# Six of eight quads by seven products in gate/up pairs 1 to 8, with ten units of low parts a pair made on GpSimd

## The chip, the cores and the metric

The kernel runs on one core of a Trainium2 chip. The core has five engines that run their own instruction queues side by side and meet at semaphores: TensorE (PE, matmuls into PSUM), VectorE (DVE), ScalarE (ACT), GpSimd (POOL) and SyncE (SP, which issues most DMAs). The metric is the device time of one execution in microseconds; lower is better.

## The reference, cut to what matters

Two layers of an encoder trunk over 256 tokens with a width of 2048, in float32. The change is in the feed-forward part of each layer:

```python
h = rmsnorm(x, norm_ffn[l])                                   # (256, 2048)
x = x + (jax.nn.silu(h @ w_gate[l]) * (h @ w_up[l])) @ w_down[l]   # D_FF = 5632
```

In front of it stand the input projection, differential attention, a short gated convolution and the output projection; a final RMSNorm ends the program.

## The kernel before

**Two-part numbers.** Every float32 product is made from three matmuls in a rounded 32-bit format. A weight unit (2 contraction tiles of 128 x 512 columns, 128x1024 in a partition) lands by DMA in `raw`; ACT copies it, rounded, to `whi` (the high part); then another engine subtracts, `wlo = raw - whi` (the low part); PE multiplies high by high, high by low and low by high. There are four places in `raw` (each two units) and five in `whi`/`wlo` (`NSPLIT`): ACT may write the high part of split n when PE has taken split n - 5. Low parts are made by DVE (`split`, L1184, and `split_quad`, L1191) and, for two units in most gate/up pairs, by POOL (`split`, L693).

**Gate/up.** The weights of gate and up are laid side by side in 22 blocks of 512 columns, taken in 11 pairs (left and right block) a layer. Of a pair's 16 units, eight positions in the contraction dimension with a left and a right unit each, some positions are done plainly: `plain(left, k)` and `plain(right, k)`, 12 matmuls each (L1861 to L1863). The others are *quads*: the 2 x 2 blocks of one position (two contraction tiles, left and right) are multiplied with the tokens' 2 x 2 blocks by seven products instead of eight, 21 matmuls (`product`, L1873 to L1875). A quad needs sums of weight blocks. One is made by DMA: POOL issues `add_b` (L687), a load that adds to what lies in `raw`, after the first load of that block has landed. The others are made in place by DVE: `first_sum` (L1199, 128x512) and `other_sums` (L1206, 128x1024). Then there are four splits in a quad: numbers 0 (1024 wide) and 1 (512 wide) are the first parts, which need no sums; 2 and 3 (1024 wide) are the second parts, which need them. Sums of the tokens' blocks ("forms") are made once a layer in the output projection's last blocks, in batches of two quads (`form_sums`, `form_high`, `form_low`).

At a pair's end ACT copies one sum (`sum_out`), DVE folds the seven-product sums into `gate_up` (`gu_fold`, L1281 to L1285) and adds the plain products (`gates_ups`, L1295), both with an operand in PSUM. In the next pair's first units ACT takes SiLU, DVE makes the hidden products (`hidden_products`, L1558, both operands in SBUF), PE turns them (`turn_hidden`, four transposes a block, L2039), ACT and DVE write them to `hidden` (`hidden_out`, `hidden_low`, L1563).

**Orders.** Each engine's order of work is written out by hand and the program is a fixed list: a `Plan` numbers the splits, loads and places in the order in which PE takes them, and each engine's function for a pair (`gu_four` for pairs 1 to 9, `gu_two` for the last) follows it. In pairs 1 to 9 positions 0 to 3 are quads and 4 to 7 are plain; the plain units stand between the quads. POOL makes the low parts of the two units of position 4 behind a wait for the sum copy of the pair before:

```python
pool.wait_ge(sum_copied, prior.number + 1)
for blk in pair.blocks:
    split(blk, POOL_UNIT)
```

SP loads in an order of its own (`load_four`), each load behind the wait that its place is free (`place_free`: the last split of what lay there is made).

## Time and profile before

| what | value |
|---|---|
| time, median of 3 runs | 2156.43 us (2156.18 to 2156.74) |
| span of the profiled execution, first to last instruction | 2155.3 us, some 1.1 us below the median |
| PE busy | 2144.2 us, 99% |
| DVE busy | 1771.7 us, 82% |
| ACT busy | 1218.7 us, 57% |
| POOL busy | 314.5 us, 15% |
| granted clock of TensorE, mean | 0.999 of full |

The profile shows one execution. The runs' times hold what lies around the span as well. A duration in it is that of one instruction from its start to its end, and instructions of one engine overlap a little, so a run of equal instructions takes less than the sum of their durations. A busy share over the whole program is a mean over stages; the adds at the ends of gate/up pairs (L1295), for one, lie between 425.6 and 1918.9 us, with the down projection of layer 0 and the front of layer 1 among them.

### The profile page before, as it was taken

What the parts mean: (1) busy time and instruction counts of PE and PEld (TensorE: products, weight loads), DVE (VectorE), ACT (ScalarE), POOL (GpSimd) and SP (SyncE); (2) the same over time, 40 slices, a digit from 0 to 9 for tenths busy, and PEclk for the clock granted to TensorE, in tenths of its full rate; (3) what the DMA queues carried; (4) which work ended last, traced back from release to release, by engine and by line L of the source; (5) the groups of instructions that cost most, each with busy time, mean ns of one, the idle gap of its engine ahead of it and who ended that gap; (6) DMA issues with size and microseconds to landing.
All of it is one profiled execution on the core that took longest, in us unless ns stands there. A gap on an engine that the chain in (4) does not pass through costs nothing.

```text
span 2155.3 us, 27924 instructions
## 1 busy us (share of the span) xinstructions
PE 2144.2 (99%) x10397; PEld 1794.4 (83%) x10397; DVE 1771.7 (82%) x2143; ACT 1218.7 (57%) x1714; POOL 314.5 (15%) x310
## 2 busy tenths in 40 slices
PE   9999999999999999999999999999999999999998
PEld 7888888888888888888888888888888888888886
DVE  5776676899899988999866666768998998988997
ACT  6454455666566555556554555546665665655564
POOL 0031120211221110000001211201112112100010
PEclk9999999999999999999999999999999999999999
DMA  9654445777777776767766444557777777756685
GB/s 349 203 183 176 176 157 189 212 218 223 246 217 229 227 229 205 227 216 221 246 200 217 171 161 157 176 194 212 218 229 232 219 222 244 221 198 219 219 240 181
DMA packets 152872, 456.81 MB, mean 212 GB/s; under 512 B 17440, under 2 KB 18080, under 8 KB 152352
## 3 DMA queue, kind: packets, MB, share of 16 engines
q1 hardware_dynamic: 132624, 416.41, 55.5%
q0 software_dynamic: 18816, 35.66, 9.8%
q10 hardware_dynamic: 1296, 2.94, 0.4%
q8 instruction: 83, 1.36, 0.2%
q14 instruction: 53, 0.43, 0.1%
HBM read 448.65 MB, written 2.10 MB: 209 GB/s over the span
## 4 chain that ended last, share of the span: by engine, by line
PE 97%; DVE 1%; ACT 1%; DMA 1%; POOL 0%; issue 0%; ACTq 0%; SPq 0%; DVEq 0%
PE bank L1861 16%; PE bank L1863 16%; PE bank L1862 16%; PE bank L1835 14%; PE bank L1875 9%; PE bank L1874 9%; PE bank L1873 9%; PE bank L1838 7%; PE bank L2039 1%; PE bank L1998 1%; PE bank L2021 1%; PE bank L1977 0%; DMA raw<-w_gu_dram 0%; POOL o_rms L675 0%; DVE wlo L1191 0%; PE bank L2007 0%
## 5 line engine op out<-in xcount | busy, mean ns | idle before, releaser
L761 ACT ACTIVATE whi<-raw 128x1024 fp32r<-128x1024 f32 x540 | 553.9, 1056 | 195.2 <-PE bank L1863 137.4
L1184 DVE TENSOR_TENSOR wlo<-raw,whi 128x1024 fp32r<-128x1024 f32 x504 | 606.9, 1229 | 65.9 <-ACT whi L761 64.9
L767 ACT ACTIVATE whi<-raw 128x1024 fp32r<-128x1024 f32 x480 | 430.0, 944 | 241.7 <-DVE raw L1206 139.6
L1191 DVE TENSOR_TENSOR wlo<-raw,whi 128x1024 fp32r<-128x1024 f32 x480 | 501.0, 1084 | 49.7 <-ACT whi L767 46.4
L1835 PE MATMUL bank<-xg,whi 128*128 128x512 f32 x1280 | 406.9, 399 | 1.0 <-DVE wlo L1440 1.0
L1861 PE MATMUL bank<-whi,xg 128*128 128x512 f32 x864 | 339.3, 393 | 0.5 <-DVE wlo L1184 0.5
L1863 PE MATMUL bank<-whi,xg 128*128 128x512 f32 x864 | 336.7, 390 | 0.0
L1862 PE MATMUL bank<-wlo,xg 128*128 128x512 f32 x864 | 336.5, 389 | 0.0
L1838 PEld LDWEIGHTS bank<-xg,wlo 128*128 128x128 f32 x1280 | 240.5, 188 | 56.9
L1838 PE MATMUL bank<-xg,wlo 128*128 128x256 f32 x1280 | 252.0, 278 | 0.0
L1835 PEld LDWEIGHTS bank<-xg,whi 128*128 128x128 f32 x1280 | 195.0, 189 | 3.3 <-DVE xg L1434 1.4
L1861 PEld LDWEIGHTS bank<-whi,xg 128*128 128x128 f32 x864 | 162.3, 188 | 34.8 <-DVE wlo L1184 1.6
L1863 PEld LDWEIGHTS bank<-whi,xg 128*128 128x128 f32 x864 | 162.2, 188 | 33.9
L1862 PEld LDWEIGHTS bank<-wlo,xg 128*128 128x128 f32 x864 | 162.3, 188 | 32.6
L687 POOL DMA_DIRECT2D raw<-w_gu_dram x84 | 72.6, 864 | 747.6 <-DMA raw<-w_gu_dram 747.6
L1861 PE MATMUL bank<-whi,hidden 128*128 128x512 f32 x416 | 162.5, 391 | 0.0
L1863 PE MATMUL bank<-whi,hidden 128*128 128x512 f32 x416 | 161.9, 389 | 0.0
L1862 PE MATMUL bank<-wlo,hidden 128*128 128x512 f32 x416 | 161.9, 389 | 0.0
L1206 DVE TENSOR_TENSOR raw<-raw 128x1024 f32<-128x1024 f32 x120 | 145.9, 1215 | 0.9
L1873 PE MATMUL bank<-whi,form_hi_gu 128*128 128x512 f32 x336 | 130.7, 389 | 0.0
L1875 PE MATMUL bank<-whi,form_lo_gu 128*128 128x512 f32 x336 | 130.7, 389 | 0.0
L1874 PE MATMUL bank<-wlo,form_hi_gu 128*128 128x512 f32 x336 | 130.7, 389 | 0.0
(161 smaller groups left out, 3050.7 us busy)
## 6 DMA issues: line engine op xcount, KB each, us to landing
raw<-w_gu_dram SPq DMA_DIRECT2D x268, 512.0 KB, 4.9
raw<-w_in_dram SPq DMA_DIRECT2D x188, 512.0 KB, 4.5
raw<-w_down_dram SPq DMA_DIRECT2D x140, 512.0 KB, 5.4
raw<-w_gu_dram SPq DMA_DIRECT2D x168, 256.0 KB, 4.2
raw<-w_out_dram SPq DMA_DIRECT2D x64, 512.0 KB, 4.4
raw<-w_gu_dram POOLq DMA_DIRECT2D x84, 256.0 KB, 5.7
raw<-w_down_dram SPq DMA_DIRECT2D x72, 256.0 KB, 4.7
raw<-w_down_dram POOLq DMA_DIRECT2D x36, 256.0 KB, 6.1
```

The lines of the kernel that those rows point to most:

```text
L761: act.activation(whi[:, blk.slot(k)], raw[:, slot, half * UNIT_KT:(half + 1) * UNIT_KT, :], ACT.Copy).then_inc(hi_ready, 1)
L767: act.activation(whi[:, quad.slot(n), 0:tiles.stop - tiles.start], raw[:, quad.raw(), tiles, :], ACT.Copy).then_inc(hi_ready, 1)
L1184: dve.tensor_tensor(wlo[:, blk.slot(k)], raw[:, slot, half * UNIT_KT:(half + 1) * UNIT_KT, :], lo_bits(whi[:, blk.slot(k)]), ALU.subtract) ...
L1191: dve.tensor_tensor(wlo[:, quad.slot(n), into], raw[:, quad.raw(), tiles, :], lo_bits(whi[:, quad.slot(n), into]), ALU.subtract).then_inc( ...
L1835: pe.matmul(b[j][:], whi[:, blk.slot(k), i, w[j]], moving[:, kt, :], start=(kt == 0), stop=False, skip_group_check=True)
L1838: done = pe.matmul(b[j][:, 0:S], wlo[:, blk.slot(k), i, w[j]], moving[:, kt, 0:S], start=False, stop=final, skip_group_check=True)
L1861: pe.matmul(b[:], x_hi, w_hi, start=(n == UNIT_KT * blk.first_unit), stop=False)
L1862: pe.matmul(b[:], x_hi, w_lo, start=False, stop=False)
L1863: done = pe.matmul(b[:], x_lo, w_hi, start=False, stop=final)
L1873: pe.matmul(into[:], x_hi, w_hi, start=start, stop=False)
L1874: pe.matmul(into[:], x_hi, w_lo, start=False, stop=False)
L1875: return pe.matmul(into[:], x_lo, w_hi, start=False, stop=stop)
```

## The change

In pairs 1 to 8 of both layers (`GU_SIXS`) positions 0 to 5 become quads and only 6 and 7 stay plain; pair 9 keeps the old form, and so do the first and the last. In the new order (`GU_SIX_ORDER`) no plain unit stands between the quads: the two units of position 6 begin the pair, those of position 7 end it, and quads follow each other. POOL makes ten low parts a pair (`GU_SIX_POOL`): the four plain units, split 0 of quad 1 and split 3 of quads 0 to 4; DVE makes the others. POOL's old wait for the sum copy isn't in the new pairs. The forms get a third batch a layer, for quads 4 and 5, and an address for it; a load now waits for the last split of its place on DVE's count and on POOL's. SP loads the new pairs in the order of the pair itself.

```diff
 
-GU_SEVENS = 4
+GU_SEVENS = 6
 DOWN_SEVENS = 10
...
-GU_FOURS = range(1, NGU // 2 - 1)
+GU_SIX_ORDER = [("left", 6), ("right", 6), ("first", 0), ("first", 1), ("second", 0), ("first", 2), ("second", 1),
+                ("first", 3), ("second", 2), ("first", 4), ("second", 3), ("first", 5), ("second", 4), ("second", 5),
+                ("left", 7), ("right", 7)]
+GU_SIX_POOL = {("left", 6), ("right", 6), ("first", 1), ("second", 0), ("second", 1), ("second", 2), ("second", 3),
+               ("second", 4), ("left", 7), ("right", 7)}
+GU_SIXS = range(1, NGU // 2 - 2)
+GU_FOURS = range(NGU // 2 - 2, NGU // 2 - 1)
...
-            if part in ("first", "second"):
+            if part == "first":
+                q.split += [plan.split_unit(q.loads, by_pool=(part, k) in by_pool), plan.split_unit(q.loads)]
+            elif part == "second":
                 q = self.quads[k]
-                q.split += [plan.split_unit(q.loads), plan.split_unit(q.loads)]
+                q.split += [plan.split_unit(q.loads), plan.split_unit(q.loads, by_pool=(part, k) in by_pool)]
             else:
-                plan.unit(blocks[part == "right"], k, by_pool=self.fours and not self.first and k == POOL_UNIT)
+                plan.unit(blocks[part == "right"], k, by_pool=(part, k) in by_pool or
+                          self.fours and not self.first and k == POOL_UNIT)
...
-            load.last = n
+            load.last["pool" if by_pool else "dve"] = n
...
-               "gu": [(shared_end - 4 * FORM, shared_end - 2 * FORM, 2), (shared_end - 8 * FORM, shared_end - 6 * FORM, 2)]}
+               "gu": [(shared_end - 4 * FORM, shared_end - 2 * FORM, 2), (shared_end - 8 * FORM, shared_end - 6 * FORM, 2),
+                      (shared_end - 12 * FORM, shared_end - 10 * FORM, 2)]}
...
             def place_free(loading):
-                for n in sorted({prior.last for prior in loading.before}):
+                for n in sorted({n for prior in loading.before for n in prior.last.values()}):
                     wait_for_split(sp, n)
...
+
+            def split_quad(quad, n, tiles):
+                pool.wait_ge(hi_ready, quad.split[n] + 1)
+                pool.tensor_tensor(wlo[:, quad.slot(n)], raw[:, quad.raw(), tiles, :], lo_bits(whi[:, quad.slot(n)]),
+                                   ALU.subtract).then_inc(pool_weights_ready, 1)
+
+            def gu_six(pair):
+                left, right = pair.blocks
+                q0, q1, q2, q3, q4, q5 = (pair.quads[k] for k in range(6))
+                add_b(q0)
+                split(left, 6)
+                add_b(q1)
+                split(right, 6)
+                add_b(q2)
+                split_quad(q1, 0, slice(0, 2))
+                add_b(q3)
+                split_quad(q0, 3, slice(0, 2))
+                split_quad(q1, 3, slice(0, 2))
+                add_b(q4)
+                split_quad(q2, 3, slice(0, 2))
+                add_b(q5)
+                split_quad(q3, 3, slice(0, 2))
+                split_quad(q4, 3, slice(0, 2))
+                split(left, 7)
+                split(right, 7)
...
                 add_b(pair.quads[3])
+                for p in GU_SIXS:
+                    gu_six(plan.pairs[layer, "gu", p])
...
+                left, right = pair.blocks
+                q0, q1, q2, q3, q4, q5 = (pair.quads[k] for k in range(6))
+                before = [b.i for b in prior.blocks]
+                split(left, 6, 7)
+                split(right, 6, 7)
+                silu(prior.layer, before[0], 0)
+                silu(prior.layer, before[0], 1)
+                act.wait_ge(raw_landed[q0.raw()][0], q0.landed())
+                split_quad(q0, 0, slice(0, 2))
+                silu(prior.layer, before[1], 0)
+                silu(prior.layer, before[1], 1)
+                act.wait_ge(raw_landed[q0.raw()][1], q0.landed())
+                split_quad(q0, 1, slice(2, 3))
+                act.wait_ge(raw_landed[q1.raw()][0], q1.landed())
+                split_quad(q1, 0, slice(0, 2))
+                hidden_out(prior.layer, before[0])
+                act.wait_ge(raw_landed[q1.raw()][1], q1.landed())
+                split_quad(q1, 1, slice(2, 3))
+                hidden_out(prior.layer, before[1])
+                second_parts(q0)
+                first_parts(q2)
+                second_parts(q1)
+                first_parts(q3)
+                second_parts(q2)
+                first_parts(q4)
+                second_parts(q3)
+                first_parts(q5)
+                second_parts(q4)
+                second_parts(q5)
+                split(left, 7, 8)
+                split(right, 7, 8)
+                sum_out(pair)
...
+                if name == "gu":
+                    dve.wait_ge(xg_ready, (2 * layer + 1) * KT + tiles.stop)
...
+            def gu_six(pair, prior):
+                left, right = pair.blocks
+                q0, q1, q2, q3, q4, q5 = (pair.quads[k] for k in range(6))
+                layer, before = prior.layer, [b.i for b in prior.blocks]
+                gates_ups(prior, 0, 1)
+                gates_ups(prior, 1, 0)
+                gates_ups(prior, 1, 1)
+                hidden_products(layer, before[0], 0)
+                hidden_products(layer, before[0], 1)
+                split_quad(q0, 0, slice(0, 2))
+                hidden_products(layer, before[1], 0)
+                hidden_products(layer, before[1], 1)
+                split_quad(q0, 1, slice(2, 3))
+                hidden_low(layer, before[0])
+                first_sum(q0)
+                split_quad(q1, 1, slice(2, 3))
+                other_sums(q0)
+                hidden_low(layer, before[1])
+                first_sum(q1)
+                split_quad(q0, 2, slice(2, 4))
+                other_sums(q1)
+                first_parts(q2)
+                first_sum(q2)
+                split_quad(q1, 2, slice(2, 4))
+                other_sums(q2)
+                first_parts(q3)
+                first_sum(q3)
+                split_quad(q2, 2, slice(2, 4))
+                other_sums(q3)
+                first_parts(q4)
+                split_quad(q3, 2, slice(2, 4))
+                first_sum(q4)
+                other_sums(q4)
+                first_parts(q5)
+                first_sum(q5)
+                split_quad(q4, 2, slice(2, 4))
+                other_sums(q5)
+                second_parts(q5)
+                gu_fold(pair)
+                gates_ups(pair, 0, 0)
...
+            def gu_six(pair):
+                left, right = pair.blocks
+                q0, q1, q2, q3, q4, q5 = (pair.quads[k] for k in range(6))
+                plain(left, 6)
+                turn_hidden(pair.layer, 2 * pair.i - 2)
+                plain(right, 6)
+                turn_hidden(pair.layer, 2 * pair.i - 1)
+                first_products(q0)
+                first_products(q1)
+                second_products(q0)
+                first_products(q2)
+                second_products(q1)
+                first_products(q3)
+                second_products(q2)
+                first_products(q4)
+                second_products(q3)
+                first_products(q5)
+                second_products(q4)
+                second_products(q5)
+                plain(left, 7)
+                plain(right, 7)
```

## Rows read from the trace of the kernel before

**Rows 1.** The page's head and its busy time by engine, share, instructions.

```profile
span 2155.3 us, 27924 instructions
...
PE 2144.2 (99%) x10397; PEld 1794.4 (83%) x10397; DVE 1771.7 (82%) x2143; ACT 1218.7 (57%) x1714; POOL 314.5 (15%) x310
```

**Rows 2.** The page's chain that ended last, by engine.

```profile
PE 97%; DVE 1%; ACT 1%; DMA 1%; POOL 0%; issue 0%; ACTq 0%; SPq 0%; DVEq 0%
```

**Rows 3.** One pair: length; busy PE, PEld, DVE, ACT, POOL; clock, DMA, GB/s.

```profile
673.20:714.95 41.75, 41.75 (x189) 34.58 (x188) 38.24 (x43) 25.48 (x32) 8.19 (x6) 1.00 0.74 226
```

**Rows 4.** Timeline of PE: start, length, line, operands; 21 matmuls from first to last row.

```profile
649.42 0.39 PE L1873 MATMUL bank<-whi,form_hi_gu 128*128 128x512 f32 x1
...
654.18 0.39 PE L1861 MATMUL bank<-whi,xg 128*128 128x512 f32 x1
```

**Rows 5.** Timeline of DVE in one pair: start, length, instruction, count.

```profile
708.57 2.36 DVE L1191 TENSOR_TENSOR wlo<-raw,whi 128x1024 fp32r<-128x1024 f32 x2 [1.18 <-ACT whi L767]
...
715.12 0.69 DVE L1281 TENSOR_TENSOR gate_up<-gate_up,bank 128x512 f32<-128x512 f32 x1 [1.92 <-ACT gate_up L818]
...
717.82 1.89 DVE L1295 TENSOR_TENSOR gate_up<-bank,gate_up 128x512 f32<-128x512 f32 x3
...
720.53 1.11 DVE L1558 SCALAR_TENSOR_TENSOR ev<-gate_up,rms_tok,ev 128x256 f32<-128x256 f32 x2
...
723.50 0.68 DVE L1191 TENSOR_TENSOR wlo<-raw,whi 128x512 fp32r<-128x512 f32 x1
```

**Rows 6.** Timeline of POOL: its two splits in the same pair.

```profile
716.18 4.79 POOL L693 TENSOR_TENSOR wlo<-raw,whi 128x1024 fp32r<-128x1024 f32 x2 [4.13 <-ACT whi L761]
```

**Rows 7.** Single lines: count, shortest/median/longest ns, first and last start.

```profile
L693 POOL TENSOR_TENSOR wlo<-raw,whi x36: 2398/2404/2417, 424.0 to 1832.6; 128x1024 fp32r<-128x1024 f32 x36
...
L669 POOL TENSOR_TENSOR q_lo<-q_scaled,q_hi x16: 740/1594/1640, 115.9 to 1327.9; 128x256 fp32r<-128x256 f32 x16
...
L687 POOL DMA_DIRECT2D raw<-w_gu_dram x84: 832/862/934, 377.1 to 1880.5; - x84
...
L1184 DVE TENSOR_TENSOR wlo<-raw,whi x504: 1204/1217/1681, 16.1 to 2135.7; 128x1024 fp32r<-128x1024 f32 x168
...
L1285 DVE TENSOR_TENSOR gate_up<-bank,gate_up x22: 1223/1224/1225, 424.3 to 1910.1; 128x1024 f32<-128x1024 f32 x22
...
L1558 DVE SCALAR_TENSOR_TENSOR ev<-gate_up,rms_tok,ev x88: 468/474/718, 428.3 to 1921.0; 128x256 f32<-128x256 f32 x88
```

**Rows 8.** Timelines of POOL and DVE at 111 us.

```profile
111.39 1.52 POOL L665 TENSOR_TENSOR q_scaled<-qk,q_scale 128x256 f32<-128x256 f32 x1 [11.15 <-DVE qk L1420]
...
111.22 4.33 DVE L1184 TENSOR_TENSOR wlo<-raw,whi 128x1024 fp32r<-128x1024 f32 x3
```

**Rows 9.** Timelines of POOL and DVE at 156 us.

```profile
156.13 0.40 POOL L667 CAST k_hi<-qk 128x256 fp32r<-128x256 f32 x1
156.61 1.59 POOL L669 TENSOR_TENSOR q_lo<-q_scaled,q_hi 128x256 fp32r<-128x256 f32 x1
...
156.16 1.44 DVE L1184 TENSOR_TENSOR wlo<-raw,whi 128x1024 fp32r<-128x1024 f32 x1
```

**Rows 10.** Timelines of POOL and DVE at 277 us.

```profile
277.28 3.67 POOL L675 TENSOR_TENSOR o_rms<-o_ms,neg_half 128x2 f32<-128x2 f32 x1 [18.45 <-ACT o_ms L983]
...
278.05 2.35 DVE L1184 TENSOR_TENSOR wlo<-raw,whi 128x1024 fp32r<-128x1024 f32 x2
```

**Rows 11.** DMA issues (KB each, us to landing), and ScalarE's high parts of quads.

```profile
raw<-w_gu_dram SPq DMA_DIRECT2D x168, 256.0 KB, 4.2
raw<-w_gu_dram POOLq DMA_DIRECT2D x84, 256.0 KB, 5.7
...
L767 ACT ACTIVATE whi<-raw 128x1024 fp32r<-128x1024 f32 x360 | 362.3, 1052 | 224.0 <-DVE raw L1206 139.6 <-PE bank L1875 45.0 <-PE bank L1863 24.4
```

**Rows 12.** Longest waits of PE: us in total, times, longest.

```profile
PE bank L1968 <- DVE unused_squares L1595: 1.2, 1, 1.2
```

**Rows 13.** An output-projection block, columns as in rows 3.

```profile
312.00:336.00 24.00, 24.00 (x112) 19.95 (x111) 14.58 (x16) 11.26 (x17) 0.00 (x0) 1.00 0.63 214
```

## What the change is predicted to do

> **What bounds the kernel now.** I read the page's busy table, then the chain of work that ended last, then the window of one gate/up pair, then the timelines of the engines inside it. TensorE (PE) is busy 2144.2 of 2155.3 us [rows 1] and the chain is 97% PE [rows 2]. In one middle pair, from the seventh fold of layer 0 to the eighth, PE is busy for all 41.75 us; VectorE (DVE) is busy 38.24 and GpSimd (POOL) 8.19 [rows 3]. So PE sets the pace with only about 3.5 us of DVE idle time behind it. One matmul takes 0.2267 us, from start to start: 21 of them lie between 649.42 and 654.18 [rows 4]. A pair is 180 such matmuls, 40.81 us, and eight transposes in the remaining 0.94.
>
> **What the change takes off PE.** A quad done plainly is two units of 12 matmuls; by seven products it is 21. Two more quads a pair save 6 matmuls, 1.36 us, so PE alone needs 40.39 us a pair. Pairs 1 to 8 of two layers are 16 pairs: at most 21.8 us (1.0%) in all. That is kept only if every operand is there in time.
>
> **What it does to DVE.** Back to back, instructions overlap by 0.08 (two of 128x1024 take 2.36, one alone 1.22), so a 128x1024 costs 1.14, a 128x512 0.60 (0.68 less 0.08) and a 128x256 hidden product 0.40 (0.474 less 0.08) [rows 5, 7]. By these steps the pair before is 22 x 1.14 + 8 x 0.60 + 4 x 0.40 = 31.5 us on operands that both lie in SBUF (splits, sums of quads, hidden products), and 6.4 us on instructions with an operand in PSUM (the fold 2.7, four gates_ups 2.5, two hidden_low 1.2): 37.9, which the 38.24 of [rows 3] confirms. The new pair has 18 wide and 12 half ones and the same four products: 20.52 + 7.20 + 1.60 = 29.3, and the same 6.4. DVE alone gets 2.2 us lighter.
>
> **What it does to POOL.** Ten low parts a pair instead of two, at 2.40 us each [rows 6, 7], and six added-load issues of 0.86: 24.0 + 5.2 = 29.2 us. Taken alone, that fits into 40.4.
>
> **But the two engines don't work side by side on this kind of operand.** This is the term that decides. At 156 us POOL's q_lo takes 1.59 us, where its shortest takes 0.74: the DVE split that runs since 156.16 ends at 157.60, and q_lo ends 0.6 after it. That split itself takes 1.44 instead of 1.22, held by the POOL copy that started 0.03 us earlier [rows 7, 9]. At 111 us three DVE splits take 4.33 instead of 2 x 1.14 + 1.22 = 3.50, and the POOL instruction that starts beside the first, q_scaled, ends 0.47 after it (112.91 against 112.44) [rows 8]: POOL gets its turn between two splits, and DVE loses 0.83 / 2 = 0.41 to each of two such turns. A wide POOL split does the same: in the old pairs the two splits end at 720.97, and the first of the two hidden products that DVE starts at 720.53 takes 0.718 instead of 0.474 (0.718 + 0.40 is their 1.11); so it could begin only at 720.77, 0.20 before POOL's end [rows 5 to 7]. So a wide POOL split shuts out a DVE instruction with two SBUF operands for 2.40 - 0.20 = 2.20 us, and waits for one in turn. The old place of the two POOL splits avoids this: they wait for the sum copy and lie beneath the fold and gates_ups, whose PSUM operands aren't touched (the fold's wide step 1223 to 1225 ns in all 22, the POOL split 2398 to 2417 ns in all 36) [rows 7]. The change leaves that shelter: the splits of quads lie amid DVE's splits and sums.
>
> The Trainium skill, SBUF — State Buffer, section "Who interferes with whom", says the same against this change: a DVE instruction with two SBUF inputs and a GpSimd instruction that reads SBUF exclude each other, and whichever starts first keeps the access for its whole length. By that rule, at 2.40 a split, the sum of both is 29.3 + 24.0 = 53.3 us a pair; a rule that they share without loss would give PE's 40.4. The rows above agree with the first, though no row shows a DVE instruction meeting a wide POOL split at its start.
>
> **The new pair, step by step.** Lower bound: time of exclusive access, 29.3 + 10 x 2.20 = 51.3 us. In the run of quads one cycle (first parts of the next quad, its first sum, the low part of the third block, its other sums; POOL's fourth block) costs 3 x 1.14 + 2 x 0.60 + 2.20 = 6.8, against PE's 21 matmuls, 4.76: PE waits some 2 us in each quad. Behind PE there are five split places, so nobody runs ahead by more than a quad. To the 51.3 comes time in which no engine uses the access. Following the queues I find: POOL's two added-load issues after R7 and after L6 of the next pair, with 0.20 before each, while DVE has only PSUM work (2.1); DVE's two hidden_low while POOL's next split waits behind the added load of quad 3 (1.2); ScalarE's copy of quad 5's third block after its sums (1.05 [rows 11]). Together 4.4, so 55.7 us a pair. Of DVE's 6.4 us on PSUM the other 5.2 lie beneath POOL's splits of L7, R7 and L6. Against 41.75 that is +13.95, times 16 = +223 us.
>
> **Edits at nothing.** The added load of quad 3 stands in POOL's queue in front of quad 0's fourth block, and needs the place that R6's split frees: load 4.2 [rows 11], issue 0.86, split 2.40, 7.5 us, against 2.72 + 0.46 + 2.04 + 2.04 + 1.36 = 8.6 of PE work from R6 to that block. The cover is 1.1; a late R6 moves both ends, so nothing is added. Added loads land 5.7 after their issue [rows 11]; a POOL split that waits for its high part holds up the added load behind it, and so the first sum two quads later, 10 us and more on. Two more quads bring 0.5 MB more into a pair that moved 9.4 MB with the DMA engines 0.74 busy [rows 3]; a longer pair has room. The third batch of forms is five DVE steps, at most 1.22 each, and a copy, in an output-projection block where DVE is busy 14.58 of 24.00 [rows 13]; if that cover were gone, 2 x 6.1 at most. The new addresses, the waits on both engines' counts before a load and the wait on xg move no work. The last two pairs keep their forms.
>
> **The sum.** The span is 2155.3 and about 1.1 lies around it, against the median of 2156.43. 2156.4 + 223 = 2380 us.
>
> **Rivals.**
> - *As built for:* POOL's splits hide fully, and the pair falls to 40.4: 2156.4 - 21.8 = 2134.6. For it: each engine's own sum fits (35.7 and 29.2). Against it: all of [rows 7 to 9]. It decides where exclusive time is so short that 29.3 + 10h + 4.4 stays under 41.75, that is h below 0.8 us, where 2.20 was read. Chance 0.06.
> - *POOL gives way in part:* a wide split may take its operands in pieces, with DVE working between without loss; with h half as long the pair is 29.3 + 11.0 + 4.4 = 44.7, +47 us, 2204. Only the last 0.44 us of a wide split has been seen to hold DVE, which leaves it open. Chance 0.09, over 2150 to 2300.
> - *POOL misses turns:* at 277 us a tiny POOL instruction takes 3.67 while DVE's splits pass it at full pace [rows 10]. One more wide DVE step, 1.14, ahead of POOL in four of six quads gives 60.3 a pair and 2453. This is the upper end of my own case.
> - *PE's clock drops:* PE's longest wait in the old run is 1.2 us [rows 12] and the granted clock 1.00 [rows 3]; the new waits are about 2 us in every quad. At the lower level (1.2 instead of 2.4 GHz) the pair's PE work is 80.8; with half of it so, 60.6, +302, 2458; with all of it, 2781. No row speaks for it. Chance 0.10. The Trainium skill, TensorE: Matmul & The Clock Gate, section "HAM oscillation", warns that a loop that waits for its data in every step can fall back to the lower clock each time; no stretch of this trace shows that.
>
> **Numbers.** My case (exclusive access, clock kept) 0.75, between 51.3 a pair (2309) and 2453. Taking in the long end of "in part" and the short end of the clock, 2240 to 2490. 0.2% is 4.3 us, about what a measurement of this kernel tells from no change. Faster: 0.06 and a little of the part case, 0.07; same 0.02; slower 0.91.
>
> **What would show it.** After: 96 matmuls fewer; middle pairs of about 56 us; POOL's wide splits well over 2.40 (one waited DVE step more) and DVE's splits up to 3.4; PE idle at low parts by POOL and DVE, some 15 us a pair; clock 1.00. POOL's splits at 2.40 and DVE's at 1.22 amid the quads would prove me wrong, and so would pairs near 40.4.

## The result, and the profile after

The changed kernel takes 2407.55 us (median of four runs, 2406.98 to 2408.37) against 2156.59 of the kernel before on the same chip: a ratio of 1.1165, 95% interval 1.1149 to 1.1181. That is +251 us; +223 had been forecast. Over the 16 changed pairs it is (2407.55 - 2156.59) / 16 = 15.7 us each, so a mean pair takes 57.4 where it took 41.75.

The page of the changed kernel: head, busy time, the slices of TensorE's granted clock, the chain that ended last.

```profile
span 2406.2 us, 28176 instructions
...
PE 2219.1 (92%) x10301; PEld 1807.4 (75%) x10301; DVE 1996.7 (83%) x2153; ACT 1274.2 (53%) x1780; POOL 675.6 (28%) x470
...
PEclk9999999999998999999999999999889989999999
...
PE 71%; DVE 20%; issue 7%; ACT 1%; POOL 1%; DMA 0%; DVEq 0%; ACTq 0%
```

PE has lost the 96 matmuls and its hold on the end: the chain was 97% PE [rows 2] and is 71%, with 20% on DVE and 7% "issue", time in which an engine waited for nothing that the profile can name. The clock's slices, all 9 before, now have four 8s.

Windows of two middle pairs, from fold to fold; columns as in [rows 3].

```profile
649.89:708.15 58.26, 47.92 (x186) 36.70 (x186) 52.05 (x43) 28.84 (x36) 31.30 (x17) 0.91 0.60 176
708.15:765.70 57.55, 47.21 (x184) 36.10 (x183) 51.91 (x43) 28.70 (x36) 30.98 (x17) 0.91 0.59 169
```

DVE is busy 52 us a pair, though its own work has become lighter (38.24 in [rows 3]). This is the first thing to see: **an engine that another one shuts out doesn't look idle. Its instruction looks long.** Two timelines of the same pair show it, DVE's and then POOL's.

```profile
655.99 5.95 DVE L1678 SCALAR_TENSOR_TENSOR ev<-gate_up,rms_tok,ev 128x256 f32<-128x256 f32 x2
...
670.44 3.42 DVE L1283 TENSOR_TENSOR raw<-raw 128x1024 f32<-128x1024 f32 x1
...
676.12 3.40 DVE L1268 TENSOR_TENSOR wlo<-raw,whi 128x1024 fp32r<-128x1024 f32 x1
...
682.92 1.21 DVE L1268 TENSOR_TENSOR wlo<-raw,whi 128x1024 fp32r<-128x1024 f32 x1
684.05 3.43 DVE L1283 TENSOR_TENSOR raw<-raw 128x1024 f32<-128x1024 f32 x1
...
690.28 2.89 DVE L1276 TENSOR_TENSOR raw<-raw 128x512 f32<-128x512 f32 x1
...
696.75 3.40 DVE L1268 TENSOR_TENSOR wlo<-raw,whi 128x1024 fp32r<-128x1024 f32 x1
...
708.15 0.69 DVE L1360 TENSOR_TENSOR gate_up<-gate_up,bank 128x512 f32<-128x512 f32 x1 [3.34 <-ACT gate_up L858]
```

```profile
655.43 3.01 POOL L706 TENSOR_TENSOR wlo<-raw,whi 128x1024 fp32r<-128x1024 f32 x1
...
658.51 3.13 POOL L716 TENSOR_TENSOR wlo<-raw,whi 128x1024 fp32r<-128x1024 f32 x1
...
670.05 2.73 POOL L716 TENSOR_TENSOR wlo<-raw,whi 128x1024 fp32r<-128x1024 f32 x1 [7.49 <-ACT whi L807]
676.03 2.41 POOL L716 TENSOR_TENSOR wlo<-raw,whi 128x1024 fp32r<-128x1024 f32 x1 [3.25 <-ACT whi L807]
...
683.62 2.78 POOL L716 TENSOR_TENSOR wlo<-raw,whi 128x1024 fp32r<-128x1024 f32 x1 [4.37 <-ACT whi L807]
...
689.66 2.95 POOL L716 TENSOR_TENSOR wlo<-raw,whi 128x1024 fp32r<-128x1024 f32 x1 [2.44 <-ACT whi L807]
696.66 2.41 POOL L716 TENSOR_TENSOR wlo<-raw,whi 128x1024 fp32r<-128x1024 f32 x1 [4.05 <-ACT whi L807]
```

Five times between 670 and 701 us a wide DVE instruction, or a half one, lasts 2.2 us longer than it does alone, each time beside a POOL split. At 676.03 POOL is first: it takes 2.41 itself, and DVE's split of 676.12 takes 3.40. At 683.62 DVE still has a split under way, which ends at 684.13; POOL's takes 2.78, some 0.4 more than alone, and then DVE's sum of 684.05 takes 3.43. Single lines of the changed kernel, with shortest, median and longest ns, answer to [rows 7]:

```profile
L716 POOL TENSOR_TENSOR wlo<-raw,whi x96: 2397/2730/3461, 431.6 to 2068.0; 128x1024 fp32r<-128x1024 f32 x96
...
L1283 DVE TENSOR_TENSOR raw<-raw x152: 1209/1219/3436, 392.2 to 2366.9; 128x1024 f32<-128x1024 f32 x152
...
L1678 DVE SCALAR_TENSOR_TENSOR ev<-gate_up,rms_tok,ev x88: 471/476/5982, 428.0 to 2171.8; 128x256 f32<-128x256 f32 x88
...
L1364 DVE TENSOR_TENSOR gate_up<-bank,gate_up x22: 1224/1224/1227, 424.0 to 2160.9; 128x1024 f32<-128x1024 f32 x22
```

POOL's splits, 2398 to 2417 before, reach 3461; the two-SBUF sums of DVE reach 3436; the fold's wide step with an operand in PSUM (L1364) is 1224 to 1227, untouched as before. The first hidden products of a pair (L1678) reach 5982 where the longest was 718. PE's waits, which were 1.2 us at most [rows 12], are now:

```profile
PE bank L1996 <- DVE wlo L1268: 116.0, 76, 2.2
PE bank L2162 <- DVE ev L1678: 54.2, 14, 4.2
PE bank L1996 <- POOL wlo L716: 4.1, 14, 0.5
```

The totals are those of the whole execution. PE waits for DVE's low parts at most 2.2 us at a time, for DVE's hidden products 4.2, and for POOL's own low parts hardly at all: POOL is on time and makes DVE late.

### The profile page after: what moved, and what is told of

Read it like the earlier page. It is cut to its first block, busy times and chain, and to the rows that moved or that the text cites. A ratio compares the mean times of both kernels' runs of the same rounds, so it can differ in the third digit from the quotient of the medians.

```text
span 2406.2 us, 28176 instructions
## 1 busy us (share of the span) xinstructions
PE 2219.1 (92%) x10301; PEld 1807.4 (75%) x10301; DVE 1996.7 (83%) x2153; ACT 1274.2 (53%) x1780; POOL 675.6 (28%) x470
## 3 DMA queue, kind: packets, MB, share of 16 engines
q1 hardware_dynamic: 137232, 416.41, 49.8%
## 4 chain that ended last, share of the span: by engine, by line
PE 71%; DVE 20%; issue 7%; ACT 1%; POOL 1%; DMA 0%; DVEq 0%; ACTq 0%
PE bank L1958 12%; PE bank L1984 11%; PE bank L1985 11%; PE bank L1986 11%; DVE wlo L1268 8%; PE bank L1961 6%; PE bank L1996 5%; PE bank L1997 5%; PE bank L1998 5%; DVE raw L1276 4%; DVE ev L1678 4%; DVE raw L1283 4%; PE bank L2162 1%; PE bank L2121 1%; POOL wlo L706 1%
## 5 line engine op out<-in xcount | busy, mean ns | idle before, releaser
L807 ACT ACTIVATE whi<-raw 128x1024 fp32r<-128x1024 f32 x608 | 549.2, 945 | 409.6 <-DVE raw L1283 251.5
L1268 DVE TENSOR_TENSOR wlo<-raw,whi 128x1024 fp32r<-128x1024 f32 (+1 forms) x512 | 606.1, 1217 | 44.7 <-ACT whi L807 42.7
L801 ACT ACTIVATE whi<-raw 128x1024 fp32r<-128x1024 f32 x476 | 486.0, 1055 | 147.7 <-PE bank L1986 90.5
L1261 DVE TENSOR_TENSOR wlo<-raw,whi 128x1024 fp32r<-128x1024 f32 x408 | 492.2, 1234 | 61.9 <-ACT whi L801 61.1
L716 POOL TENSOR_TENSOR wlo<-raw,whi 128x1024 fp32r<-128x1024 f32 x96 | 264.1, 2751 | 342.8 <-ACT whi L807 342.8
L1961 PEld LDWEIGHTS bank<-xg,wlo 128*128 128x128 f32 x1280 | 240.4, 188 | 56.9
L1996 PE MATMUL bank<-whi,form_hi_gu 128*128 128x512 f32 x464 | 194.9, 420 | 82.4 <-DVE wlo L1268 82.4
L1283 DVE TENSOR_TENSOR raw<-raw 128x1024 f32<-128x1024 f32 x152 | 244.7, 1610 | 2.6
L1985 PE MATMUL bank<-wlo,xg 128*128 128x512 f32 x608 | 245.7, 404 | 0.0
L706 POOL TENSOR_TENSOR wlo<-raw,whi 128x1024 fp32r<-128x1024 f32 x68 | 181.1, 2682 | 91.9 <-ACT whi L801 91.9
L1998 PE MATMUL bank<-whi,form_lo_gu 128*128 128x512 f32 x464 | 190.4, 410 | 0.0
L1997 PE MATMUL bank<-wlo,form_hi_gu 128*128 128x512 f32 x464 | 190.1, 410 | 0.0
L1996 PEld LDWEIGHTS bank<-whi,form_hi_gu 128*128 128x128 f32 x464 | 92.0, 198 | 120.3 <-DVE wlo L1268 97.1
```

The source lines that it names most:

```text
L801: act.activation(whi[:, blk.slot(k)], raw[:, slot, half * UNIT_KT:(half + 1) * UNIT_KT, :], ACT.Copy).then_inc(hi_ready, 1)
L807: act.activation(whi[:, quad.slot(n), 0:tiles.stop - tiles.start], raw[:, quad.raw(), tiles, :], ACT.Copy).then_inc(hi_ready, 1)
L1261: dve.tensor_tensor(wlo[:, blk.slot(k)], raw[:, slot, half * UNIT_KT:(half + 1) * UNIT_KT, :], lo_bits(whi[:, blk.slot(k)]), ALU.subtract) ...
L1268: dve.tensor_tensor(wlo[:, quad.slot(n), into], raw[:, quad.raw(), tiles, :], lo_bits(whi[:, quad.slot(n), into]), ALU.subtract).then_inc( ...
L1283: dve.tensor_tensor(o_and_b, o_and_b, a_bh.to_broadcast([P, 2, COLS]), ALU.add).then_inc(second_sums, 1)
L1961: done = pe.matmul(b[j][:, 0:S], wlo[:, blk.slot(k), i, w[j]], moving[:, kt, 0:S], start=False, stop=final, skip_group_check=True)
```

## The experiments

Pairs below are (median - that of before) / 16 + 41.75 unless two folds are named. The first four kernels shared one chip (2156.68 for before), the last four another (2156.28).

**1. The changed kernel with POOL writing instead of reading.** POOL's ten splits a pair become two memsets each into the same place, behind the same wait; the low parts of these units are left out. The plain units' `split` is replaced in the same way (not shown).

```diff
-                pool.tensor_tensor(wlo[:, quad.slot(n)], raw[:, quad.raw(), tiles, :], lo_bits(whi[:, quad.slot(n)]),
-                                   ALU.subtract).then_inc(pool_weights_ready, 1)
+                fill_slot(quad.slot(n))   # two memsets of wlo[:, slot]
```

> The changed kernel, but GpSimd's ten units a pair are each two fills of the same place with zeros instead of a subtraction (the low parts of these units are left out). The fills write SBUF and read nothing; queue, waits and added loads stay. Theory (a GpSimd instruction that reads SBUF and a VectorE instruction with two SBUF operands shut each other out): VectorE is never held, its own 35.7 us a pair fit, and the pair falls to TensorE's 40.4 to 42: 2135 to 2165 us, VectorE's splits at 1.22 us all through. Rival 1 (GpSimd is late by its own length and queue, no exclusion): as far as two fills take as long as a subtraction, the pairs stay near 57 us, 2400. Rival 2 (six quads in a row without plain units starve TensorE by the chain of sums): pairs of 50 us and more whatever GpSimd does, 2290 or more.

Measured: 2140.05 us (2139.28 to 2141.56), ratio 0.9924 (0.9909 to 0.9939). Window of one pair, fold to fold:

```profile
667.48:707.94 40.46, 40.46 (x184) 33.37 (x183) 35.97 (x43) 29.43 (x36) 24.02 (x27) 1.00 0.88 251
```

POOL is still busy 24 us (two fills take 1.97 where a split took 2.40), but DVE has only 35.97 us of work and PE has no gap. So the new order, the added loads, the waits on two counts and ACT are in time, and the 267 us between this kernel and the changed one come from what POOL's splits do and its fills don't: they read. The theory's range holds and both rivals are out. (A split and a fill also differ in kind; a POOL instruction that reads one operand wasn't run here, but [rows 9] has one, a copy beside which a DVE split took 1.44 us instead of 1.22.)

**2. The kernel before with POOL reads, and 3. with POOL fills, amid the quads.** Four subtractions of 128x1024 on other data, or eight memsets of the same size, stand in POOL's queue behind the third added load of pairs 2 to 7 in both layers (12 pairs). Each waits for the one before it (that wait isn't shown), and nothing waits for their result.

```diff
+                        for _ in range(4):
+                            pool.tensor_tensor(junk, resid[...], resid[...], ALU.subtract)
```
```diff
+                        for _ in range(8):
+                            pool.memset(junk, 0.0)
```

> The kernel before with four extra GpSimd subtractions of 128x1024 in pairs 2 to 7 of both layers, that read a tensor which nobody writes there and write a place that nobody reads yet; they stand amid VectorE's splits, and nobody waits for them. Theory: each shuts VectorE out for 2.2 us, 8.8 a pair, against some 3.5 us of idle time: +5.3 us in 12 pairs, 2220 us (2195 to 2245). Rival (the two engines don't hinder each other): 2156, with VectorE's splits at 1.22.

> The same place in the kernel before with eight fills of 128x1024 instead of the four subtractions: GpSimd writes and doesn't read. Theory (the shared access is one for reading): 2156 to 2160, VectorE's splits at 1.22. Rival (any GpSimd work on SBUF holds VectorE): VectorE's instructions lengthen by the fills' time, up to 2220.

Measured: with reads 2280.63 us (2275.9 to 2282.72), ratio 1.0568 (1.055 to 1.0585); with fills 2156.19 (2155.81 to 2158.01), ratio 0.9999 (0.999 to 1.0009). The four reads in POOL's timeline, and DVE's timeline beside them:

```profile
680.23 11.57 POOL L744 TENSOR_TENSOR gate_up<-resid 128x1024 f32<-128x1024 f32 x4
```

```profile
680.23 3.28 DVE L1211 TENSOR_TENSOR raw<-raw 128x512 f32<-128x512 f32 x1
683.44 6.14 DVE L1203 TENSOR_TENSOR wlo<-raw,whi 128x1024 fp32r<-128x1024 f32 x2
689.49 3.38 DVE L1218 TENSOR_TENSOR raw<-raw 128x1024 f32<-128x1024 f32 x1
```

Four DVE instructions that take 0.60 + 3 x 1.14 = 4.0 alone fill 680.23 to 692.87: DVE loses 8.6 us to four reads, 2.15 each, against the 2.20 of the prediction. The eight fills lie at much the same place and cost nothing:

```profile
683.42 8.39 POOL L744 MEMSET gate_up<- 128x1024 f32 x8
```

The fills came out as expected. With reads the size was expected too small: 3.5 us of idle DVE time were to absorb part of the loss, and +10.3 a pair ((2280.63 - 2156.68) / 12) is more than the whole of it. DVE's idle time absorbed nothing. In the pair of these rows, from fold to fold (670.65 to 723.72), DVE is busy 47.7 of 53.1 us, so idle 5.35, where it was idle 3.5 of 41.75. The granted clock fell here too (mean 0.977); what that adds isn't shown.

The Trainium skill, SBUF — State Buffer, section "Who interferes with whom", says that a DVE instruction with two SBUF inputs contends with a GpSimd instruction that reads SBUF and not with one that only writes it. The runs agree: 2.15 us a read, nothing for a fill.

**4. All low parts on DVE; 5. four units, and 6. two units on POOL.** The changed kernel with a smaller set of POOL's units. With none, POOL only issues the added loads. With four, these are the plain ones of positions 6 and 7. With two, those of position 6, behind the wait on the copied sum that the kernel before had.

```diff
-GU_SIX_POOL = {("left", 6), ("right", 6), ("first", 1), ("second", 0), ("second", 1), ("second", 2), ("second", 3),
-               ("second", 4), ("left", 7), ("right", 7)}
+GU_SIX_POOL = set()                                                    # none
+GU_SIX_POOL = {("left", 6), ("right", 6), ("left", 7), ("right", 7)}   # four
+GU_SIX_POOL = {("left", 6), ("right", 6)}                              # two
```

> The changed kernel with all low parts of the six-quad pairs on VectorE, GpSimd with the added loads alone. Theory: nothing shuts VectorE out; its work is 29.3 + 10 x 1.14 + 6.4 = 47.1 us a pair and some 3 us of waits at the fold: about 50, so 2156 + 16 x 8.5 = 2290 (2245 to 2320), faster than the changed kernel though VectorE does ten units more a pair. Rival (no exclusion, VectorE is simply short of time): taking 11.4 us off VectorE helps, so giving them back makes it slower than 2407.

> The changed kernel, but GpSimd makes only the four plain units of a pair (left and right of the two quads that keep eight products, after the fold), and VectorE makes the six quads' units. Between ten GpSimd units (57.4 us a pair) and none (48.85 us, all low parts on VectorE). Theory (a GpSimd unit costs VectorE its own wait only where VectorE has two-SBUF-operand work at that time, which it has less of beside the plain units): 47 to 49 us a pair, 2240 to 2275 us. Rival (each unit moved costs the same, (57.4 - 48.85) / 10 = 0.86 us a pair): 52.3 us, 2325 us.

> The changed kernel, but GpSimd makes only the two plain units of quad 6, behind the wait on the evicted sum that the kernel before had for its plain units; VectorE makes all others. Theory (these two lie beside VectorE's work that reads PSUM, so that they take work off VectorE for nothing): 48.85 less 2 x 1.22 to 48.85 less 2 x 2 us a pair, 45 to 46.5 us: 2208 to 2232 us, still slower than before, since VectorE alone then has more than 41.75 us of work in a pair. Rival (linear in the units, 48.85 + 2 x 0.86 = 50.6 us): 2298 us.

Measured: none 2269.82 us (2269.2 to 2270.18), ratio 1.0524 (1.0509 to 1.054), 48.85 a pair between two folds. Four 2284.55 (2284.02 to 2284.76), 1.0594 (1.0576 to 1.0612), 49.8. Two 2242.92 (2242.71 to 2243.61), 1.0402 (1.0386 to 1.0417), 47.2. The expectation for none holds, and its rival, slower than 2407, is out: with ten more units for DVE to make, the kernel is 8.6 us a pair faster than the changed one. None of the expectations for four and two holds: four units are worse than none, two save 1.7 and not 2.4 to 4.

To see why, I cut a pair in two at PE's products with the forms (operand `form_hi_gu`): from the last of a pair to the first of the next (the *plain stretch*: position 7, the fold, position 6, the transposes and the first two products of quad 0) and the *run of quads*. These windows are one pair each of the changed kernel and of the three variants, none, four and two.

```profile
648.61:668.65 20.04, 15.90 (x65) 12.20 (x64) 17.16 (x18) 9.14 (x14) 13.91 (x9) 0.91 0.76 208
668.65:706.87 38.22, 31.64 (x120) 23.91 (x118) 34.89 (x26) 19.70 (x22) 17.39 (x8) 0.91 0.51 159
```

```profile
666.16:680.83 14.67, 13.95 (x66) 11.13 (x64) 14.21 (x20) 8.56 (x13) 2.59 (x3) 1.00 0.87 256
680.83:715.01 34.18, 29.17 (x120) 21.44 (x118) 32.90 (x35) 20.03 (x22) 2.59 (x3) 1.00 0.65 182
```

```profile
668.89:684.50 15.61, 14.34 (x66) 11.06 (x64) 13.47 (x17) 8.57 (x13) 11.51 (x8) 1.00 0.88 247
684.50:718.73 34.23, 29.17 (x120) 21.45 (x118) 31.59 (x33) 20.06 (x22) 3.50 (x3) 1.00 0.61 179
```

```profile
657.66:671.30 13.64, 13.64 (x65) 11.30 (x64) 12.97 (x19) 8.45 (x13) 7.36 (x5) 1.00 0.86 260
671.30:704.78 33.48, 29.08 (x119) 21.44 (x118) 32.20 (x34) 20.04 (x22) 2.60 (x3) 1.00 0.68 192
```

| POOL's units | plain stretch | run of quads |
|---|---|---|
| before (two, four quads) | 13.64 | 28.10 |
| ten fills (1) | 13.67 | 26.79 |
| none (4) | 14.67 | 34.18 |
| four (5) | 15.61 | 34.23 |
| two, sheltered (6) | 13.64 | 33.48 |
| ten, as changed | 20.04 | 38.22 |

(The first two lines are read in the same way.) In the run of quads DVE sets the pace of the variants: with no POOL unit or four it takes 34.2, and PE waits there for DVE's low parts (80.3 and 80.5 us in the whole execution, where the fill kernel's PE waits 1.5). The plain units that four takes from DVE lie outside that run, where DVE had time; in the plain stretch POOL's units of position 6, begun without the wait, now hold the hidden products (893 ns in the mean against 523 with two). Two sheltered units bring the stretch back to 13.64. And with POOL's five units inside the run it takes 4.0 us longer than with none, though DVE has nine instructions fewer in it (26 against 35). DVE's busy time there, 34.89, is about the 23.98 that the fill kernel has in its run (26 instructions, too) plus the five holds of the timeline above (3.42, 3.40, 3.43, 2.89 and 3.40 where 1.22, 1.22, 1.22, 0.68 and 1.22 are the lengths alone): 10.98, 2.2 each.

**7. The hidden products ahead of POOL's next unit.** In the changed kernel POOL makes R6 and quad 1's unit without a pause, and the first two hidden products of the pair fill 655.99 to 661.94, against 0.87 alone. Here POOL waits first for the two hidden products of the left block of the pair before; the count in the code doesn't take in the right block's, though the expectation speaks of all.

```diff
                 add_b(q2)
+                pool.wait_ge(hidden_made, (pair.layer * NGU + 2 * pair.i - 1) * QT)
                 split_quad(q1, 0, slice(0, 2))
```

> The changed kernel, with one more wait: before the first part of quad 1's unit GpSimd waits until the hidden products of the pair before are written. In the changed kernel that product waited through two successive GpSimd instructions (5.95 us for two lines), and TensorE then stood 3.76 us ahead of its transposes. Theory (a wait behind the second instruction can be taken out of the pair): TensorE's 3.76 us wait shrinks by the second instruction's 2.4 to 3.1 us, the granted clock behind it stays higher, the pair goes from 57.4 to about 54.5 to 55.5 us, 16 pairs: 2360 to 2375 us. Rival (the sum of the instructions that exclude each other is unchanged, so the delay only moves to the next quad): 2395 to 2408 us.

Measured: 2383.7 us (2383.32 to 2384.74), ratio 1.1055 (1.1039 to 1.1071): 56.0 a pair, 1.5 less than changed. The two pairs of hidden products in DVE's timeline, and PE's waits in all:

```profile
707.32 3.10 DVE L1679 SCALAR_TENSOR_TENSOR ev<-gate_up,rms_tok,ev 128x256 f32<-128x256 f32 x2
...
711.48 3.01 DVE L1679 SCALAR_TENSOR_TENSOR ev<-gate_up,rms_tok,ev 128x256 f32<-128x256 f32 x2
```

```profile
PE bank L1997 <- DVE wlo L1269: 140.4, 96, 2.2
PE bank L2163 <- DVE ev L1679: 22.5, 28, 1.0
```

The truth lies between the two. PE's waits for hidden products fall from 54.2 us to 22.5, as the theory has it; its waits for DVE's low parts rise from 116.0 to 140.4, as the rival has it. The hold has not gone: quad 1's unit now holds the second block's products (3.01 instead of 0.87). In one pair the plain stretch fell from 20.04 to 15.72 and the run of quads rose from 38.22 to 39.61. (Most pairs of this run take 55.3 or 56.9 us; this one is of the shorter.)

**8. Work for PE in its waits.** Behind the longest waits the changed kernel's matmuls are slow. PE's timeline around the hidden products, and windows of 2 us there, with columns as in [rows 3], the granted clock third from the end:

```profile
661.99 0.65 PE L2162 MATMUL bank<-ident,ev 128*128 128x128 f32 x4 [3.76 <-DVE ev L1678]
...
663.22 0.63 PE L1986 MATMUL bank<-whi,xg 128*128 128x512 f32 x1
663.65 0.63 PE L1984 MATMUL bank<-whi,xg 128*128 128x512 f32 x1
```

```profile
662.00:664.00 2.00, 2.00 (x8) 1.68 (x9) 2.00 (x4) 1.11 (x2) 0.55 (x1) 0.66 1.03 333
664.00:666.00 2.00, 2.00 (x6) 1.54 (x5) 2.00 (x4) 0.00 (x0) 0.00 (x0) 0.50 0.82 165
666.00:668.00 2.00, 2.00 (x12) 1.65 (x12) 1.40 (x2) 0.53 (x2) 0.00 (x0) 0.99 0.00 0
```

After 3.76 us of waiting the granted clock is at the lower level (0.50, 1.2 GHz) and matmuls start 0.43 apart (663.22, 663.65), until they start 0.23 apart again from 666.13 on, 12 in the last window. The same follows two waits of 2.1 in the run of quads. The experiment gives PE products of zeros there, which add nothing to an open bank.

```diff
+                add_zeros(left, 12)   # ahead of the hidden product's transposes
+                add_zeros(left, 8)    # ahead of quad 1's second products
+                add_zeros(left, 5)    # ahead of quad 5's first products
+                add_zeros(left, 8)    # ahead of quad 4's second products
```

> The changed kernel, with products of zeros that add nothing to an open bank put into TensorE's four waits of a pair (12 ahead of the hidden product's transposes, 8 ahead of quad 1's second half, 5 ahead of quad 5's first, 8 ahead of quad 4's second), so that TensorE has work there. It tells what the lower granted clock behind the waits (about 23 matmuls of a pair 0.427 us apart and not 0.227) costs. Theory (the slower matmuls lie on the chain): the granted clock stays near 1.00 and the pair loses 0.5 to 1.5 us: 2384 to 2400 us. Rival (what TensorE loses there it makes up in the next wait for VectorE): 2403 to 2411 us with the clock at 1.00.

Measured: 2400.43 us (2400.29 to 2402.1), ratio 1.1134 (1.1117 to 1.115), mean clock 0.998 against 0.97. That lies between the two ranges. The two stretches of one pair:

```profile
647.39:665.93 18.54, 17.16 (x78) 13.32 (x77) 16.36 (x17) 8.56 (x13) 13.98 (x9) 1.00 0.84 225
665.93:704.33 38.40, 34.13 (x141) 25.40 (x139) 35.78 (x27) 20.23 (x22) 16.11 (x8) 1.00 0.49 152
```

With the clock at 1.00 a mean pair is 0.45 us shorter (7.1 / 16), less than the theory's least. The plain stretch gains (18.54 against 20.04), the run of quads doesn't (38.40 against 38.22): there, as far as one pair of each tells, what slow matmuls lose PE would only have waited for DVE. In ten of the 16 pairs of the changed kernel 21 to 25 matmuls are slow, some 4.6 us of PE's time; the net gain from keeping the clock up is 0.45.

The pair shown is the shortest of this run's middle pairs (56.9 us against 57.3), and the 0.45 is not the clock's price alone. In the other middle pairs DVE is busy 52.5 us where the changed kernel's pair of 708.15 has 51.91, and its first two hidden products take 6.43 (at 711.69) where 5.89 (at 713.59) were seen: with the zeros, the holds fell otherwise. What the clock alone costs is not shown; an estimate is 0.45 + 0.54 = 1.0 us a pair, if the longer hold is lost in full.

## Why the prediction was right, and where not

- **PE's saving:** right. 96 matmuls fewer, and with POOL's reads gone the kernel does become faster. It gains 16.6 us of the 21.8 at most. The other 5 lie inside its pairs, which take 40.4 to 41.8 us from fold to fold with PE busy nearly throughout; why is open.
- **The exclusive access, the term that decides:** right in kind and size. 2.20 us a split had been read off a single overlap of 0.20; reads in the old kernel cost 2.15 each, the run of quads shows 2.2, and a quad's cycle of 6.8 stands in DVE's timeline (a first sum at 675.52, the next at 682.32; the four cycles from 668.71 to 696.15 are 6.86 in the mean). Over a whole pair DVE's busy time grew from 35.97 with fills to 52.05, by 16.1: 11.0 in five holds of the run and 5.1 in the two hidden products. These are seven splits, and the prediction's sum has 7 x 2.20 = 15.4 for them. The other three, L7, R7 and L6, lie beside PSUM work, as it says.
- **Nothing else at a cost:** right. ACT, the added loads, the third batch of forms and the new waits show little; the fill kernel has them all and loses at most 0.3 us a pair (5.2 / 16).
- **The 4.4 us in which no engine uses the access:** right in sum, by luck. In the timelines of the pair shown, neither a DVE instruction with two SBUF operands nor a POOL split runs for 3.9 us. But the parts are others: 0.8 around POOL's two issues where 2.1 were expected, 1.8 around the two hidden_low where it was 1.2, and 1.17 for ScalarE's copy (1.05).
- **What made the pair longer than 55.7:** mostly the three splits that don't hold DVE. The table divides the pair shown (58.26 us, one of the longer) by who uses the access, from DVE's and POOL's timelines:

| us of the pair | in the sum | measured |
|---|---|---|
| DVE's own instructions with two SBUF operands (measured with fills) | 29.3 | 29.75 |
| seven POOL splits that hold DVE | 15.4 | 16.0 |
| L7, R7 and L6 | 6.6 | 8.6 |
| nobody | 4.4 | 3.9 |

  The sum puts L7, R7 and L6 in at 2.20 each. But POOL has the access to itself there for 8.6 us in all, 0.56 of R6 with them, because DVE is on PSUM or idle. DVE's wait ahead of the fold, 3.34 us at 708.15, lies beneath L7 and R7. The prediction doesn't name this wait, though [rows 5] show 1.92 of it in the kernel before. It isn't mainly PE's delay: it is 2.61 in the fill kernel, where PE has no gap, and 0.36 with all low parts on DVE (the two rows below, in this order). With four units on POOL it is 2.64, with two 0.33. So it is long where POOL makes the splits of position 7 and DVE has none left ahead of the fold.

```profile
707.94 0.69 DVE L1376 TENSOR_TENSOR gate_up<-gate_up,bank 128x512 f32<-128x512 f32 x1 [2.61 <-ACT gate_up L874]
...
716.29 0.69 DVE L1343 TENSOR_TENSOR gate_up<-gate_up,bank 128x512 f32<-128x512 f32 x1 [0.36 <-ACT gate_up L841]
```

- **The hidden products:** the prediction doesn't name them as what R6 and quad 1's unit hold; its sum has 2 x 2.20 for the two splits. Both of a block's products were held, by two POOL splits in a row (2.74 and 3.29 us), or a single one by both (5.95 at 482.31): 5.1 us in the pair shown. Making POOL wait for them is worth 1.5 us a pair net (experiment 7).
- **"Clock 1.00":** wrong. The rival that I gave 0.10 came true in small: the level falls behind two or three waits of most pairs, and keeping it up is worth 0.45 us net (experiment 8). The Trainium skill, TensorE: Matmul & The Clock Gate, section "HAM oscillation", had warned of it for loops that wait for data; the trace agrees that the level falls, and in the run of quads the slow matmuls cost nothing that shows (38.40 us with the clock up, 38.22 without).
- **PE's idle time:** 10.3 us of the pair shown (58.26 - 47.92) and not 15, as slow matmuls count as busy, and hardly any of it at POOL's low parts (4.1 us in the whole execution, and 1.8 at plain units), where the prediction had both engines' low parts hold PE.
- **The other rivals:** "as built for" and "gives way in part" are out by experiments 1 and 2. "POOL misses turns" is out as well: the longest split of a quad by POOL takes 3461 ns, 1.06 us more than alone, less than one wide DVE step. It is DVE that misses turns, in the hidden products.

The two remedies, 1.5 us from experiment 7 and 0.45 from experiment 8, were not run at once; that they add up is not shown. No version tried beats the kernel before while it makes all low parts: the best, two units on POOL, has 45 us of DVE work in a pair where PE needs 40.4.

## What to carry to other kernels

Before moving work to an engine that is 15% busy, look at what the two engines read at the same time, and judge a move by what it costs the other: here a low part that DVE makes in 1.14 us kept DVE out for 2.2 when POOL made it. The same POOL splits cost DVE little where it works on PSUM (0.24 us for both splits in the kernel before: 1.11 for two hidden products in [rows 5], where 0.87 is their time alone), so the place matters as well as the count. And when busy time grows on an engine whose work has shrunk, compare the shortest with the longest of one instruction: here exclusion showed in DVE's durations, not in its waits.

## What was not expected of the hardware

- A DVE instruction can be passed over twice: where POOL's next split stood ready in its queue, one hidden product of 0.47 us lasted 5.95 (482.31 to 488.26), through the ends of two POOL splits. In other pairs DVE got in between the same two (at 658.65 in the pair shown).

```profile
482.31 5.95 DVE L1678 SCALAR_TENSOR_TENSOR ev<-gate_up,rms_tok,ev 128x256 f32<-128x256 f32 x1
...
481.76 3.00 POOL L706 TENSOR_TENSOR wlo<-raw,whi 128x1024 fp32r<-128x1024 f32 x1
...
484.72 3.25 POOL L716 TENSOR_TENSOR wlo<-raw,whi 128x1024 fp32r<-128x1024 f32 x1
```

- A wait's length alone doesn't decide whether the granted clock falls. In the changed kernel it fell behind 2.15 us at 679.58 (the first matmul took 0.72); in experiment 7 it stayed at 1.00 in a pair with a wait of 2.13 at 673.36 (the first took 0.50). In the changed kernel itself a wait of 3.76 at 661.99 was followed by the lower level, and one of 3.77 at 1859.20 was not (0.66 and 1.00 in the 2 us windows from 662 and from 1860). What else differs I did not settle.
- Memsets by POOL, 0.99 us each and eight in a row, left DVE's two-SBUF instructions at 1218 and 1229 ns in the mean, as before.
